# A new order for the first blocks of a hybrid decoder layer: gates before halo and scores, and small work moved between VectorE, ScalarE and GpSimd

**Profiler page.** One profiled execution on the slowest core, in us unless ns is written; L12 is line 12 of the kernel. 1 busy time (PEld: TensorE's weight loads), 2 busy tenths in 40 slices (PEclk: granted clock), 3 DMA queues, 4 the chain that ended last, 5 costly groups with the idle time before them and its releaser, 6 DMA issues.

```text
span 676.3 us, 11179 instructions; the slowest of 8 cores (674.5 to 676.3 us)
## 1 busy us (share of the span) xinstructions
PE 640.6 (95%) x3649; PEld 285.8 (42%) x3649; DVE 316.2 (47%) x488; ACT 311.9 (46%) x521; POOL 88.3 (13%) x122
## 2 busy tenths in 40 slices
PE   5688999999999999999999999999999999999995
PEld 3333443444444443443444444444444444444442
DVE  6724845646235363554443443343433444444445
ACT  4558677675237374687777222222222222222224
POOL 1420000040000000001000311122112121222110
PEclk9979999999999999999999999999999999999998
DMA  8977422902943223209991850311014000511113
GB/s 234 315 203 102 117 73 32 154 4 27 178 103 83 68 65 95 69 1 145 166 166 23 114 74 1 94 34 60 2 66 122 32 32 31 156 65 63 32 63 155
DMA packets 25831, 61.17 MB, mean 90 GB/s; under 512 B 3376, under 2 KB 15792, under 8 KB 23856
## 3 DMA queue, kind: packets, MB, share of 16 engines
q0 software_dynamic: 7904, 25.17, 21.3%
q1 hardware_dynamic: 17728, 35.03, 18.3%
q10 hardware_dynamic: 144, 0.26, 0.1%
HBM read 62.09 MB, written 8.39 MB: 104 GB/s over the span
## 4 chain that ended last, share of the span: by engine, by line
PE 79%; ACT 6%; DVE 4%; DMA 3%; issue 3%; SPq 3%; DVEq 0%; POOL 0%; ACTq 0%; POOLq 0%
PE psum L322 46%; PE psum L570 12%; PE psum L592 8%; ACT arena L726 5%; PE psum L509 4%; DMA arena<-win 3%; DVE arena L1016 2%; SPq L1509 2%; PE psum L429 1%; PE psum L422 1%; PE psum L540 1%; PE psum L375 1%; DVE arena L1024 1%; PE psum L549 1%; DMA arena<-arena 1%
## 5 line engine op out<-in xcount | busy, mean ns | idle before, releaser
L322 PE MATMUL psum<-arena 128*128 128x512 bf16 x1664 | 383.3, 380 | 5.0 <-DVE arena L1245 2.1
L322 PEld LDWEIGHTS psum<-arena 128*128 128x128 bf16 x1664 | 160.1, 98 | 208.5 <-issue 21.2
L726 ACT ACTIVATE arena<-psum 128x512 bf16<-128x512 f32 (+1 forms) x260 | 145.9, 593 | 192.2 <-PE psum L322 168.6
L1016 DVE TENSOR_TENSOR arena<-psum,arena 128x512 f32<-128x512 f32 (+2 forms) x143 | 106.3, 746 | 152.7 <-PE psum L570 56.7
L726 ACT ACTIVATE arena<-arena 128x512 f32<-128x512 f32 (+3 forms) x159 | 103.0, 659 | 116.7 <-DVE arena L1016 101.6
L1016 DVE TENSOR_TENSOR arena<-arena 128x512 f32<-128x512 f32 (+3 forms) x99 | 63.2, 645 | 82.1 <-ACT arena L726 72.5
L570 PE MATMUL psum<-arena 128*128 128x512 bf16 x384 | 98.6, 379 | 0.0
L1391 POOL TENSOR_TENSOR arena<-arena 128x512 f32<-128x512 f32 (+4 forms) x57 | 58.4, 1029 | 159.3 <-DVE arena L1024 156.8
L1024 DVE SCALAR_TENSOR_TENSOR arena<-psum,arena 128x512 f32<-128x512 f32 (+2 forms) x52 | 37.0, 711 | 52.3 <-PE psum L570 45.5
L726 ACT ACTIVATE arena<-psum,arena 128x512 bf16<-128x512 f32 (+4 forms) x58 | 35.6, 646 | 50.4 <-PE psum L509 34.6
L592 PE MATMUL psum<-arena 128*128 128x512 bf16 x256 | 57.4, 379 | 0.0
(11 more groups left out here) (70 smaller groups left out, 221.4 us busy)
## 6 DMA issues: line engine op xcount, KB each, us to landing
arena<-win POOLq DMA_DIRECT2D x11, 1024.0 KB, 16.7
arena<-xtok SPq DMA_DIRECT2D x16, 512.0 KB, 5.7
arena<-xm SPq DMA_DIRECT2D x15, 512.0 KB, 12.7
arena<-arena SPq DMA_DIRECT2D x96, 67.5 KB, 2.0
out<-arena POOLq DMA_DIRECT2D x12, 512.0 KB, 3.0
arena<-win SPq DMA_DIRECT2D x8, 512.0 KB, 15.9
arena<-wo POOLq DMA_DIRECT2D x3, 1024.0 KB, 28.4
arena<-arena SPq DMA_DIRECT2D x32, 67.4 KB, 2.1
```

The lines of the kernel that those rows point to most:

```text
L322: ins = e.matmul(bank(b), lhsT=w[:, c, kc, :], rhs=src[:, kc, :], start=kc == 0, stop=kc == KC - 1)
L726: return e.activation(out=out, in_=in_, func=func, **kw)
L1016: return e.tensor_tensor(out=out, in0=in0, in1=in1, op=op)
```

**Old kernel.**

| what | value |
|---|---|
| median of the runs | 678.38 us |
| profiled execution, its own time | 677.85 us |
| its span on the slowest core | 676.3 us (cores 674.5 to 676.3) |
| TensorE busy | 640.6 us (95%) |
| VectorE, ScalarE, GpSimd busy | 316.2, 311.9, 88.3 us |
| TensorE in 200 to 676 us | 465.12 us busy of 476 |
| TensorE's wait for VectorE's cast of the first Q weights, near 20 us | 2.1 us |
| DMA share in 13 to 32 us | 1.00, at 323 GB/s |

**Task.**

```python
D_MODEL, BATCH, SEQ = 1024, 4, 4096
def reference(x, mem, positions, norm_g, w_in, ...):
    h = rmsnorm(x, norm_g[l])
    proj = h @ w_in[l]
    (q, k, v, g_attn, u_conv, g_conv, q_cross, g_cross, merge) = jnp.split(proj, SPLIT_POINTS, axis=-1)
    # branch A: 8 query heads of 64, 2 key/value heads, window 128, sinks, ALiBi
    a = sliding_window_attention(q, k, v, positions, attn_sinks[l])
    y_attn = (a * jax.nn.silu(g_attn)) @ w_o_attn[l]
    c = conformer_conv(u_conv, ...)                  # GLU, depthwise 31, LayerNorm, swish
    y_conv = (c * jax.nn.silu(g_conv)) @ w_pw[l] + b_pw[l]
    m = memory_cross_attention(q_cross, rmsnorm(mem, mem_norm_g[l]), w_mem_kv[l])
    y_cross = (m * jax.nn.silu(g_cross)) @ w_o_cross[l]
    gates = jax.nn.sigmoid(merge).reshape(B, S, N_BRANCH, D_MODEL)
    merged = gates[:, :, 0] * y_attn + gates[:, :, 1] * y_conv + gates[:, :, 2] * y_cross
    return rmsnorm(x + merged @ w_out[l], final_norm_g)
```

**Patch.** The order on TensorE becomes: K and squares of group 0, Q, V, halo squares, gates 0 and 1, halo K and V, gates 2 and 3, scores 0, K and squares of group 1, attend 0, and so on, each attend step one place later in the list of products. The halo is normalised by eight VectorE instructions instead of eight scalings and two products on GpSimd. Half of the mask and distance table (columns 2 and 3) and half of group 1's squares go to GpSimd. The first warm-up run of dummy products has 90 instead of 34.

```diff
     def SQ_AT(bi, kc):
-        return (0 if bi == 0 else 1 + 4 * bi) + piece_of[bi][kc] + 1
+        p = piece_of[bi][kc]
+        if bi == 1:
+            return ("sqP", p + 1) if p < 2 else ("sqA", 4 + p)
+        return "sqA", (0 if bi == 0 else 4 * bi - 1) + p + 1
...
 # TensorE
-            warm(34)
+            warm(90)
             raw_k_and_stats(0, 6, 0)
             raw_q(0, 0, 7)
             raw_q(0, 1, 1)
             raw_q(0, 2, 2)
             raw_q(0, 3, 3)
+            v_unit(0, 4)
             halo_stats(0)
-            v_unit(0, 4)
-            halo_unit(5)
+            ga_unit(0, 0)
+            ga_unit(0, 1)
+            halo_unit(0)
+            ga_unit(0, 2)
+            ga_unit(0, 3)
             scores(0)
+            raw_k_and_stats(1, 7, 6)
+            attend(0)
             scores(1)
-            for c in range(4):
-                ga_unit(0, c)
-            attend(0)
-            scores(2)
-
-            raw_k_and_stats(1, 7, 6)
-            attend(1)
-            scores(3)
             raw_q(1, 0, 6)
             raw_q(1, 1, 7)
-            attend(2)
+            attend(1)
+            scores(2)
             raw_q(1, 2, 6)
             raw_q(1, 3, 7)
+            attend(2)
+            scores(3)
+            stats_unit(2, 6)
+            v_unit(1, 7)
             attend(3)
-            stats_unit(2, 6)
             scores(4)
-            v_unit(1, 7)
...
 # ScalarE
             act(sqh, xh, AF.Square).then_inc(S("sqh"), 1)
+            cast("ga0", w_ga[:, 0], w_ga_f[:, 0])
             rstd_of("ssh", rstd[0][:, TG:TG + HALO], HALO, 1)
-            cast("ga0", w_ga[:, 0], w_ga_f[:, 0])
             cast("ga1", w_ga[:, 1], w_ga_f[:, 1])
+            ga_gates(0)
             exps(0)
-            exps(1)
-            piece_squares(1, 0)
-            ga_gates(0)
-            piece_squares(1, 1)
             piece_squares(1, 2)
             piece_squares(1, 3)
+            rstd_of(("ss", 1), rstd[1], TG, 2)
             inverse(0)
-            exps(2)
-            rstd_of(("ss", 1), rstd[1], TG, 2)
-            inverse(1)
-            exps(3)
-            e.wait_ge(S("hh"), 2)
+            exps(1)
             piece_squares(2, 0)
             piece_squares(2, 1)
-            inverse(2)
+            inverse(1)
+            exps(2)
             piece_squares(2, 2)
             piece_squares(2, 3)
-            inverse(3)
+            inverse(2)
+            exps(3)
             e.wait_ge(S("q"), 8)
             rstd_of(("ss", 2), rstd[0][:, 0:TG], TG, 3)
+            inverse(3)
             exps(4)
...
 # VectorE
             table_columns(0)
             raw(0, 0)
-            table_columns(1)
+            table_columns(1).then_inc(S("bias"), 1)
             for p in range(1, len(pieces[0])):
                 raw(0, p)
-            table_columns(2)
-            table_columns(3).then_inc(S("bias"), 1)
...
             v_out(0)
+            e.wait_ge(S("rstd"), 2)
+            for kc in range(KC):
+                ins = stt(hTh[:, kc, :], xh[:, kc, :], col(C_GX + kc), rstd[0][:, TG:TG + HALO], ALU.mult, ALU.mult)
+                if kc % 4 == 3:
+                    ins.then_inc(S("hh"), 1)
...
             sums(0)
+            k_scaled(1)
             attended(0)
-            k_scaled(1)
-            sums(1)
-            attended(1)
             normed(1, (0, 1))
             q_scaled(1, 0)
             q_scaled(1, 1)
+            sums(1)
+            normed(1, (2, 3))
+            attended(1)
+            normed(1, (4, 5))
+            q_scaled(1, 2)
+            q_scaled(1, 3)
             sums(2)
-            normed(1, (2,))
+            normed(1, (6, 7))
             attended(2)
-            normed(1, (3,))
-            q_scaled(1, 2)
-            normed(1, (4, 5))
-            q_scaled(1, 3)
+            v_out(1)
             sums(3)
-            normed(1, (6, 7))
+            normed(2, (0, 1, 2, 3))
             attended(3)
-            v_out(1)
-            normed(2, range(KC))
+            normed(2, (4, 5, 6, 7))
...
 # GpSimd
-            e.wait_ge(S("xh"), 16)
-            e.wait_ge(S("consts"), 16)
-            for kc in range(KC):
-                ins = e.tensor_scalar(out=xgh[:, kc, :], in0=xh[:, kc, :], scalar1=consts[:, C_GX + kc:C_GX + kc + 1],
-                                      scalar2=None, op0=ALU.mult)
-            ins.then_inc(S("xgh"), 1)
-            e.wait_ge(S("xgh"), 1)
-            e.wait_ge(S("rstd"), 2)
-            for p in range(2):
-                tt(hTh[:, 4 * p:4 * p + 4, :], xgh[:, 4 * p:4 * p + 4, :],
-                   rstd[0][:, TG:TG + HALO].unsqueeze(1).to_broadcast([128, 4, HALO]), ALU.mult).then_inc(S("hh"), 1)
+            e.wait_ge(S("table_step"), DISTANCE_STEPS)
+            dm = dtmp[2]
+            done = 0
+            for j in range(2, 4):
+                c0, c1 = j * 128, 512 + j * 128
+                for out, in_, head in ((bias_tables[:, :, c0:c0 + 128], dm, j),
+                                       (bias_tables[0:64, :, c1:c1 + 128], dm[64:128], 4 + j),
+                                       (bias_tables[64:128, :, c1:c1 + 128], dm[0:64], 4 + j)):
+                    if done > 0:
+                        e.wait_ge(S("biasP"), done)
+                    e.tensor_scalar(out=out, in0=in_, scalar1=-8.0 * SLOPES[head], scalar2=None,
+                                    op0=ALU.mult).then_inc(S("biasP"), 1)
+                    done += 1
+            e.wait_ge(S("biasP"), done)
             for c in range(2, 4):
                 e.wait_ge(S("w_ga%d" % c), 16)
                 e.tensor_copy(out=w_ga[:, c], in_=w_ga_f[:, c]).then_inc(S("cast_ga%d" % c), 1)
+            e.wait_ge(*banks.full(("ss", 0)))
+            for p in range(2):
+                k0, k1 = pieces[1][p]
+                e.wait_ge(S("x1_%d" % p), 16)
+                tt(sqx[1][:, k0:k1, :], xs[1][:, k0:k1, :], xs[1][:, k0:k1, :], ALU.mult).then_inc(S("sqP"), 1)
```

More of the change, by code:

```diff
@@ L256, in build_program @@
     w_ga_f = A.view(gX_off, [4, KC, 128], F32)
-    xgh = A.view(hT_off + 2 * SLAB + 2048, [KC, HALO], F32)
     posf = A.view(gA_off, [NPOS], F32)
@@ L297, in z_banks @@
         return 6 if t < 13 else 2 * (t - 13)
+    DISTANCE_STEPS = 7
     with contextlib.ExitStack() as stack:
@@ L333, in stats_unit @@
                 for kc in range(KC):
-                    e.wait_ge(S("sqA"), SQ_AT(bi, kc))
+                    sq, at = SQ_AT(bi, kc)
+                    e.wait_ge(S(sq), at)
                     ins = e.matmul(bank(b), lhsT=ones_bf, rhs=sqx[bi][:, kc, :], start=kc == 0, stop=kc == KC - 1)
@@ L409, in scores @@
                     e.wait_ge(S("bias"), 1)
+                    e.wait_ge(S("biasP"), 6)
                     e.wait_ge(S("khalo"), 1)
@@ L1236, in _ @@
             distances()
+            assert step[0] == DISTANCE_STEPS
             table_columns(0)
             raw(0, 0)
-            table_columns(1)
+            table_columns(1).then_inc(S("bias"), 1)
             for p in range(1, len(pieces[0])):
                 raw(0, p)
-            table_columns(2)
-            table_columns(3).then_inc(S("bias"), 1)
             e.wait_ge(S("w_q0"), 16)
@@ L1531, in _ @@
             e.wait_ge(S("h"), 16)
-            e.wait_ge(S("sqA"), SQ_AT(1, 7))
+            e.wait_ge(S("sqP"), 2)
+            e.wait_ge(S("sqA"), SQ_AT(1, 7)[1])
             x_load(3)
```

**Effect.** The kernel now needs 1.1% less time.

The kernel after takes 0.9892 of the time before (95% interval 0.9874 to 0.9910), 7.3 us less than 678.44 us, so about 671.1 us. Two of its eleven runs were disturbed ones and are left out; the other nine lie between 668.75 and 672.88 us, a spread of 4.1 us where the runs of before agree within 1.5 us. The profiled execution took 668.9 us, nearer the lower end, with a span of 667.3 us on its slowest core (core 5) against 676.3 us before. The cores now differ: 663.5 to 667.3 us, where before they lay within 1.8 us.

What follows compares the result with a forecast made beforehand. TensorE was taken to bound the kernel. Of 14 us above a full TensorE at full clock between 30 and 80 us, about 4.5 us would not come back, so 9.5 us off: 669 us, range 664 to 675.

Steps and rivals of the forecast that it cites:

- 14 us of loss on TensorE between 30 and 80 us: TensorE from 30 to 80 us: 10.7 us idle plus some 3.5 us from the fallen clock, above a full TensorE.
- The halo and the slow clock: TensorE's 2.89 us wait for GpSimd's halo and the slow clock behind it should go, worth about 3 + 3.5 us.
- the normalising on VectorE: At the halo: normalising on VectorE, with gates 0 and 1 ahead, should remove TensorE's wait and slow clock, about 3 + 3.5 us.
- The chains of 50 to 80 us: TensorE's waits there, 4.96 us idle: products between each scores step and its attend step should hide over half, 3 us.
- The stall for group 1's squares: On ScalarE, group 1's last squares stand behind gates, a table load and first exponentials: about 2 us of stall left.
- The way to a slower kernel: TensorE waits over 3 us at group 1's squares, the clock falls again, reciprocals queue behind: 680 us; slower by over 2% 0.02.

**Why the prediction was right, and where it was not.**

The main cause is the order on TensorE: products that need nothing from the halo (the 128 tokens ahead of a core's own) stand ahead of it. With the new orders on TensorE, ScalarE and VectorE alone, and nothing moved to another engine, the kernel took 0.9897 of its time before, 7.0 of the 7.3 us that the whole change gained (0.9892); with the moves alone and the old orders 0.9986. That is the time of the slowest core; on a middle core the order gave 7.8 us (675.7 to 667.9) and the moves on top of it 3.0 us more (664.9).

- **Where the time was.** The forecast put 14 us of loss on TensorE between 30 and 80 us: 10.7 us idle and 3.5 us for work under a fallen clock, the rest only shifting. That held: in the traces the gates of group 1, the second 512 tokens, start 8.2 us earlier and the span is 9.0 us shorter, and the idle time fell to 5.8 us.
- **The halo and the slow clock, forecast at 6.5 us.** The mechanism was right: before, TensorE stood 2.89 us for the halo and then ran at 1.2 GHz (granted clock 0.50) from 35 to 40 us. (On cores 2 and 6 it stood for the halo only 0.6 us twice and then 1.0 us for the copy of the halo's K and V, and the clock of 35 to 40 us was 0.50 and 0.76 there too.) Putting the gates ahead of halo and scores, and nothing else, took 4.9 us off (0.9928), with the clock at 1.00 until 40 us. The size was off: that run paid new waits of 2.8 us in all for the first exponentials, now behind the gates, and the clock fell there, to 0.83.
- **The step that failed** is that "the normalising on VectorE" would help to make the wait for the halo go. It wasn't needed: with the order alone and the halo still on GpSimd, TensorE didn't wait for it. And it did not shorten the work: behind the halo's reciprocal root GpSimd took 2.50 us with the order alone, since its scalings were done by then, and VectorE took 5.45 us on the slowest core. The wait there was still 2.10 us, with the clock falling behind it, so that 16 products took 5.30 us that took 3.62 on a core without the fall. VectorE's instructions were held by GpSimd's, which read the on-chip memory SBUF beside them: one by a square that the change had put there, for 1.6 us, and two by casts of gate weights, for 0.8 us each. With GpSimd's squares started only after the halo, the kernel took 0.9841, 3.5 us less than the kernel after. All of that gain is on the slow cores: in the profiled execution of the kernel after, a square met the halo on cores 5 and 7 alone, and they were the two slowest. By the Trainium skill, "SBUF — State Buffer", section "Who interferes with whom", a VectorE instruction with two SBUF inputs contends with a GpSimd instruction that reads SBUF; the trace agrees, since the halo's instruction has two such inputs and took 1.98 us, beside a GpSimd product of 1.97 us, instead of 0.34.
- **The chains of 50 to 80 us (exponentials, reciprocals, scalings), forecast at 3 us.** The idle time there fell by 3.7 us, from 4.96 to 1.30. As a part of the run time it is less: the whole new order beats the run with only the gates put ahead by 2.1 us.
- **The stall for group 1's squares, forecast at about 2 us,** is there: 2.10 us. With the order alone, and so all four pieces of squares on ScalarE, it was 3.8 us. In the time of the slowest core the moves' gain and the held halo's loss cancelled: order alone and whole change differ by less than either's interval. No run made the move of the squares by itself, so what of the moves' 3.0 us on a middle core is theirs isn't shown.
- **The sum.** 9.5 us were forecast, 669 us; 7.3 us came, about 671.1 us, inside the range. The square beside the halo, whose removal gives 3.5 us, is more than enough for the 2 us that are missing: without it the change gives 10.8 us, about 1 us more than was forecast. So the forecast came near in part by luck, with a loss that it had not seen against gains that it had put somewhat low.
- **The way to a slower kernel,** a wait at group 1's squares that brings the slow clock back and cancels the gain, came true in its first two steps only. In the run with the order alone the wait was 3.8 us and the clock 0.68 in 40 to 50 us, and the kernel was still 7.0 us faster than before.

What stays open: the kernel after spreads over 4.1 us, and only one of its shorter executions was profiled. In its run of 672.88 us the cores at a mean clock of 0.990 took 670.8 and 671.3 us, and those at 0.997 and above 662.6 to 663.5 us, so the spread goes with the clock. In which stretch it fell in that run wasn't seen. Holding GpSimd's squares back brought the spread to 0.7 us over four runs. What the longer run of dummy products does by itself wasn't tried, nor the halo, the table or the squares moved one at a time; with the old orders all the moves together gave about 1 us.

**What to carry to other kernels.**

Look first for products that need nothing from the late operand and put them ahead of it on TensorE: that gave 4.9 us, and 7.0 us together with products between each scores step and its attend step. With it no wait for the late operand was left, though its work stayed on GpSimd. Before moving work to an engine that seems idle, look at what runs beside it in the same microseconds: with half of group 1's squares on GpSimd the wait for them was 1.7 us shorter, but one square held a VectorE instruction that TensorE waited for, and one more wait, which kept GpSimd's squares off those instructions, took 3.5 us from the slowest core's time. Count a wait on TensorE of about 2 us as more than its length when the clock falls behind it, and look at every core, since the slowest of eight sets the time.

**What the runs showed of the hardware that was not expected.**

- VectorE instructions with two SBUF inputs (128x128, f32 to bf16) took 0.34 us alone, up to 1.98 us beside a GpSimd product of 1.97 us, and 1.18 us beside GpSimd casts of 1.04 and 1.11 us: one VectorE instruction is held until about 0.15 us after the GpSimd instruction ends. The spread between cores shows it too: the same eight took 2.97 us on cores 4 and 6, where one cast ran beside them and the squares began after they were done, 3.71 to 3.84 us on four cores with two casts, and 5.45 and 5.46 us on cores 5 and 7, with two casts and a square in their midst:

```profile
30.66 2.97 DVE L1029 SCALAR_TENSOR_TENSOR arena<-arena 128x128 bf16<-128x128 f32 x8 [0.62 <-ACT arena L734]
...
34.15 3.75 POOL L1400 TENSOR_TENSOR arena<-arena 128x1024 bf16<-128x1024 f32 x2 [2.24 <-DMA arena<-xm]
```

  These two rows are the timeline of core 4 of the kernel after.
- VectorE instructions with only one tensor input were held as well: on the same core a TENSOR_SCALAR of 128x128 (f32 to f32) took 1.93 us beside the second square, where the shortest took 0.27. On this core TensorE waited for none of them.

```profile
L1025 DVE TENSOR_SCALAR arena<-arena x6: 274/474/1930, 35.3 to 38.7; 128x128 f32<-128x128 f32 x4, 128x512 bf16<-128x512 f32 x2
```

- The same wait of about 2.1 us was followed by the lower clock on some cores and not on others: after the halo on core 5 and not on core 7 (2.10 and 2.09 us), after group 1's squares on core 2 (0.67 in 45 to 50 us) and not on core 1 (1.00), each 2.1 us. One kernel's cores so ended between 663.5 and 667.3 us.
